# Modulation product with the weights stationary and the conditioning columns moving

## The edit

The four 128 x 128 column blocks of a chunk become the stationary operand, for each of the eight row blocks, and the two conditioning columns become the moving operand. The result is columns already: 4 x 2 columns of a PSUM bank. VectorE adds the bias straight from there. The copy by ScalarE and the "modT" groups, with the buffer between them, are gone, so the plan has twelve groups fewer.

```diff
--- before.py
+++ after.py
@@ -65,9 +65,7 @@
 def psum_plan():
 
     g = [("vec", 0, "dve"), ("vec", 1, "dve")]
-    for c in range(4):
-        g += [("mod", c, "act")] + ([("modT", c - 1, "dve")] if c else [])
-    g += [("modT", 3, "dve")]
+    g += [("mod", c, "dve") for c in range(4)]
     g += [("hT", f, "dve") for f in range(KT)]
     g += [("xrnn", j, "act") for j in range(KT)]
     g += [("qlat", t, "dve") for t in range(NT)] + [("kvlat", t, "dve") for t in range(NT)]
@@ -75,7 +73,7 @@
         g += [("lru", (n, s), "act") for s in range(2)]
         if n % 2 == 1:
 
-            g += [("mod", 4 + n // 2, "act"), ("modT", 4 + n // 2, "dve")]
+            g += [("mod", 4 + n // 2, "dve")]
     g += [("qlT", f, "act") for f in range(3)] + [("ckvT", f, "act") for f in range(2)]
     for n in range(8):
         if n < 3:
@@ -208,7 +206,6 @@
         at_qlT = take(3 * NTOK)
         qlT = view(at_qlT, 3, NTOK)
         pT = view(at_qlT, 2, NTOK)
-        mrow = [view(at_qlT + 512 * b, 512)[0:2] for b in range(2)]
         scratch = [view(at_qlT + 512 * b, 512) for b in range(2)]
         lgT = view(at_qln, NTOK)[0:NR]
         at_ckvT = take(2 * 512)
@@ -640,10 +637,6 @@
                     act.activation(hi, whole, ACT.Copy).then_inc(hi_made["act"], 1)
                 if who == "act":
                     act.wait_ge(filled, n + 1)
-                if kind == "mod":
-                    if which >= 2:
-                        act.wait_ge(filled, done("modT", which - 2))
-                    act.activation(mrow[which % 2], b[0:2, :], ACT.Copy).then_inc(freed["act"], 1)
                 if kind == "xrnn":
                     j = which
                     if j >= 2:
@@ -1018,7 +1011,7 @@
                         dve.tensor_copy(ones_r, ones).then_inc(exact_ready, 1)
                         dve.tensor_copy(upper_r, upper).then_inc(exact_ready, 1)
                         softplus_cols()
-                elif kind == "modT":
+                elif kind == "mod":
                     c4 = 4 * which
                     pv = b[:, 0:8].rearrange("p (j c) -> p j c", c=2)
                     for c in range(2):
@@ -1289,12 +1282,9 @@
                     if which == 0:
                         pe.wait_ge(silu_ready, 1)
                     w = weights(("mod", which))
-                    for f in range(KT):
-                        mm = pe.matmul(b[0:2, :], silu_c[:, f, :], w[:, f, :], start=(f == 0), stop=(f == KT - 1))
-                elif kind == "modT":
-                    pe.wait_ge(*out_of("mod", which))
                     for jb in range(4):
-                        mm = pe.transpose(b[:, 2 * jb:2 * jb + 2], mrow[which % 2][:, P * jb:P * jb + P], ident[0:2, 0:2])
+                        for f in range(KT):
+                            mm = pe.matmul(b[:, 2 * jb:2 * jb + 2], w[:, f, P * jb:P * jb + P], silu_c[:, f, :], start=(f == 0), stop=(f == KT - 1))
                 elif kind == "h2T":
                     t, half = which
                     pe.wait_ge(xs_ready, NT + t + 1)
```

## What the kernel has to compute

```python
def modulation(cond, w_mod, b_mod):          # cond (1, 1024), w_mod (1024, 6144)
    m = jax.nn.silu(cond) @ w_mod + b_mod
    return [t[:, None, :] for t in jnp.split(m, 6, axis=-1)]

sh1, sc1, g1, sh2, sc2, g2 = modulation(cond, lw['w_mod'], lw['b_mod'])
h = rms_norm(x, lw['norm1_g']) * (1.0 + sc1) + sh1
mix = token_mixer(h, ...)                    # RG-LRU, attention, merge
x = x + g1 * mix
h = rms_norm(x, lw['norm2_g']) * (1.0 + sc2) + sh2
return x + g2 * hier_moe(h, lw)              # 16 experts
```

## Where the time went without the edit

| | before |
|---|---|
| time, median of 3 runs (lowest to highest) | 925.63 us (925.39 to 925.86) |
| span of the profiled execution | 922.8 us |
| TensorE busy | 855.7 us (93%) |
| VectorE busy | 603.0 us (65%) |
| ScalarE busy | 466.2 us (51%) |
| GpSimd busy | 105.0 us (11%) |
| products of the "mod" groups (L1293) | 192 records, 87.0 us, 607 ns mean |
| transposes of the "modT" groups (L1297) | 48 records, 4.6 us |

### Its profile

The page is one execution under the profiler, slowest core; times in us unless marked ns, Lnnn a source line. Parts: engine busy times, 40 slices in busy tenths (PEclk is TensorE's granted clock), DMA queues, the critical chain, the costliest instruction groups (busy, mean ns, idle before and its releaser), DMA issues.

```text
span 922.8 us, 11410 instructions
## 1 busy us (share of the span) xinstructions
PE 855.7 (93%) x3804; PEld 577.5 (63%) x3804; DVE 603.0 (65%) x1043; ACT 466.2 (51%) x679; POOL 105.0 (11%) x66
## 2 busy tenths in 40 slices
PE   4879999998998899999989769999999999999995
PEld 0145552224554465699977657878787878787873
DVE  0344326677665634343186579898989898989897
ACT  0201146774553333413342448585858585858581
POOL 6000000000002900136563100000000000000000
PEclk9999999999999999999999979999999999999998
DMA  9942255533205002022450518696969686968661
GB/s 263 391 168 92 91 191 195 209 116 122 92 0 183 0 3 90 1 92 92 162 197 8 183 29 331 216 335 214 331 214 327 223 330 214 331 217 328 219 234 68
DMA packets 72879, 163.81 MB, mean 178 GB/s; under 512 B 2088, under 2 KB 4752, under 8 KB 72848
## 3 DMA queue, kind: packets, MB, share of 16 engines
q1 hardware_dynamic: 70656, 159.65, 48.6%
q0 software_dynamic: 688, 1.57, 0.9%
q10 hardware_dynamic: 1504, 2.19, 0.7%
HBM read 161.67 MB, written 1.73 MB: 177 GB/s over the span
## 4 chain that ended last, share of the span: by engine, by line
PE 54%; DVE 2%; POOL 1%; DMA 1%; ACT 1%; issue 0%; DVEq 0%; ACTq 0%
PE bank L1471 10%; PE bank L1472 10%; PE bank L1473 10%; PE bank L1449 5%; PE bank L1272 4%; PE bank L1274 4%; PE bank L1273 4%; PE bank L1509 2%; PE bank L1508 2%; DVE mem L847 1%; POOL ring_r L572 1%; PE bank L1325 1%; DMA mem<-in_w_out 1%; PE bank L1457 1%; PE bank L1407 1%; PE bank L1479 1%
## 5 line engine op out<-in xcount | busy, mean ns | idle before, releaser
L847 DVE TENSOR_TENSOR w_lo<-mem,w_hi 128x1024 fp32r<-128x1024 f32 x192 | 229.4, 1219 | 27.7 <-ACT w_hi L794 26.9
L794 ACT ACTIVATE w_hi<-mem 128x1024 fp32r<-128x1024 f32 x192 | 198.2, 1056 | 52.2 <-PE bank L1473 51.5
L1325 PE MATMUL bank<-mem 128*128 128x384 f32 x384 | 131.6, 500 | 7.3 <-DVE mem L852 4.6
L847 DVE TENSOR_TENSOR mem<-mem 128x128 f32<-128x128 f32 (+10 forms) x160 | 94.8, 598 | 51.1 <-ACT mem L674 22.9
L1325 PEld LDWEIGHTS bank<-mem 128*128 128x128 f32 x384 | 73.7, 196 | 57.8 <-issue 4.8
L1471 PE MATMUL bank<-w_hi,xe_hi 128*96 128x512 f32 x256 | 101.4, 396 | 0.0
L1473 PE MATMUL bank<-w_hi,xe_lo 128*96 128x512 f32 x256 | 100.5, 393 | 0.0
L1472 PE MATMUL bank<-w_lo,xe_hi 128*96 128x512 f32 x256 | 100.4, 392 | 0.0
L1293 PE MATMUL bank<-mem 128*2 128x512 f32 x192 | 87.0, 607 | 3.8 <-DVE mem L851 2.5
L572 POOL TENSOR_TENSOR ring_r<-mem,ring_r 128x1024 fp32r<-128x1024 f32 x28 | 71.0, 2563 | 109.6 <-ACT ring_r L640 109.2
L1293 PEld LDWEIGHTS bank<-mem 128*2 128x2 f32 x192 | 15.6, 86 | 69.5 <-issue 60.7
(11 more groups left out here) (213 smaller groups left out, 1390.5 us busy)
## 6 DMA issues: line engine op xcount, KB each, us to landing
mem<-in_exp_w SPq DMA_DIRECT2D x48, 2048.0 KB, 8.8
mem<-in_w_mod SPq DMA_DIRECT2D x12, 2048.0 KB, 8.0
mem<-in_w_in SPq DMA_DIRECT2D x8, 2048.0 KB, 7.8
mem<-in_w_o_rnn SPq DMA_DIRECT2D x2, 2048.0 KB, 10.9
mem<-in_w_out SPq DMA_DIRECT2D x2, 2048.0 KB, 7.8
mem<-in_w_o_mla SPq DMA_DIRECT2D x1, 2048.0 KB, 7.5
mem<-in_w_in SPq DMA_DIRECT2D x1, 1536.0 KB, 13.1
out<-mem ACTq DMA_DIRECT2D x3, 512.0 KB, 2.7
```

Of the source, the lines that this page charges most:

```text
L794: act.activation(w_hi[p % PRING], piece_of(p), ACT.Copy).then_inc(hi_ready, 1)
L847: return dve.tensor_tensor(out, a, b, op, **kw)
L1325: mm = pe.matmul(b[:, 0:NTOK], w[:, f, P * (which % 4):P * (which % 4) + P], hT[:, f, :], start=(f == 0), stop=(f == KT - 1))
```

## On the chip

The edit cost 5.5% of the run time.

The change made the kernel slower: 977.27 us (972.78 to 979.81, 4 runs) against 925.51 us of the kernel before in the same comparison (923.82 to 925.86), a ratio of 1.0548 with a 95% interval of 1.0511 to 1.0585. The span of the profiled execution is 977.6 us.

What follows compares the result with a forecast made beforehand. The prediction took TensorE to bound the kernel where the change acts. About 1 us saved at the start and 7 us in the RG-LRU stage made 8 us less, 917.5 us, with a range of 911 to 988.

Steps and rivals of the forecast that it cites:

- TensorE bounds the stretches where the change acts: At the modulation chunks: TensorE is the bound, ScalarE and VectorE have slack; a pair of RG-LRU products and one chunk repeat every 10.89 us.
- A 128-column load sets the pace, 111 ns a record, a chunk 7.1 us: In each turned chunk: 64 loads at 111 ns take 7.1 us in place of 8.10, saving 1.0.
- the sum: Whole kernel: the savings at the start and in the RG-LRU stage make 8 us less, 917.5 us; chance of faster 0.49.
- The row behind the 111 ns: L1449 as nearest row for the turned chunks: 48 loads of 128 columns under 192 moving columns in 5.34 us.
- Seven of eight chunks of the RG-LRU stage save 1 us each: RG-LRU stage: seven chunks count, 7 us; the last lies behind the last RG-LRU product, where VectorE's tail releases TensorE.
- 1 us saved at the start: First four chunks: chunk 0 hides under a transfer, the others give about 1 us at the start of the hT transposes.
- The way to the other side: the stream doesn't raise the clock: All turned chunks: clock stays at 1.2 GHz, 222 ns a record, 14.2 us a chunk, some 985 us; chance of slower 0.44.
- The sign given for it: First chunk of before: half pace, 14 records in 7.99 us against 16 in 7.03, until TensorE had worked some microseconds.
- The choice between the two: Whole kernel: faster 0.49, within 0.2% 0.07, slower 0.44; the low clock held nearly as likely as the 917.5 us.

## Looking back

### Why the prediction was wrong

The main cause of the outcome is TensorE's clock. The stream of weight loads with two moving columns each ran at 1.2 GHz: 256 such records took 213 ns each at the start, and in the RG-LRU stage the granted clock fell from 1.00 to 0.50 within a chunk. The same kernel with the two columns repeated to 128, with the same instructions and loads, showed 1.00 there and took 919.93 us instead of 977.27.

The starts of four events on TensorE and the end of the span, in us, read from the traces of five kernels, give the account. "64 columns" and "128 columns" are the kernel after with its two moving columns repeated to that many; in the last kernel only the eight chunks of the RG-LRU stage are turned, and the first four are as before.

| event | before | after | 64 columns | 128 columns | RG-LRU stage alone turned |
|---|---|---|---|---|---|
| hT transposes | 49.84 | 68.94 | 69.03 | 52.95 | 51.71 |
| first RG-LRU record | 127.23 | 147.89 | 147.88 | 131.47 | 129.09 |
| first record behind the stage | 214.28 | 270.32 | 225.74 | 209.39 | 249.81 |
| first product behind VectorE's tail | 223.06 | 277.66 | 235.63 | 219.22 | 257.25 |
| end of the span | 922.8 | 977.6 | 934.8 | 918.0 | 955.1 |

After against before: 20.7 us later at the first RG-LRU record (147.89 - 127.23), 35.4 us more in the stage (122.43 against 87.05), 1.4 us less behind it, and 0.2 us in all the rest. That is 54.8 us between the two profiled executions; the medians are 51.8 us apart.

Step by step:

- **TensorE bounds the stretches where the change acts.** Right for the kernel after: it is busy without a gap in the first four chunks, and what a chunk of the RG-LRU stage gained or lost moved the stage. At full clock it isn't so at the start, where the kernel with 128 columns waits for the transfers of chunks 1 and 2 (1.88 and 3.28 us).
- **A 128-column load sets the pace, 111 ns a record, a chunk 7.1 us.** The size was right and its condition wrong. At full clock, with 64 or 128 moving columns, a chunk takes 7.09 and 7.15 us. With two columns the clock isn't full. This step failed: "Moving columns cost nothing now; loads set the pace" took the pace of full clock from a row in which 192 columns moved per load, and put the clock's price at nothing in the sum. What the step put at 111 ns measured 213 ns for 256 records in a row at the start. The row behind the 111 ns is also of another kind: it holds products of operands rounded to fp32r, 48 products in 48 records, while a float32 product has two records. That float32 loads at full clock have the same pace was not known from it.
- **Seven of eight chunks of the RG-LRU stage save 1 us each.** Right at full clock only: with 128 columns the period is 9.74 us against 10.89, so 1.15 less. From a chunk to the RG-LRU records behind it are 7.15 us against 8.10, and from these to the next chunk 2.59 against 2.79. The stage takes 77.92 us against 87.05, 9.1 less, and 1.05 of that is given back in the wait for VectorE behind it (9.83 us from the stage's end to the product behind the wait, against 8.78), which leaves 8.1 against the 7 forecast.
- **1 us saved at the start.** Not found, and the prediction doesn't work this term out. With 128 columns the hT transposes start 3.1 us later than before. Chunk 2 waits for its transfer until 35.73 us, where it started at 34.44 before, and the clock isn't full behind that wait (0.82). At 111 ns a record the two chunks left would end at 49.9 us (an estimate), level with the 49.84 of before and no gain. A fall of the clock behind a wait of this kind also came up where the first four chunks were as before (a chunk of 8.72 us in place of 7.03), so one execution each doesn't tell how much of the 3.1 us belongs to the turned form.
- **The way to the other side: the stream doesn't raise the clock.** The mechanism was as named at the start, and in the RG-LRU stage it took the other form, a clock that was full and fell. The prices were near: the first four chunks were to end at 71 us and ended at 69, because the prediction doubled 111 ns to 222 and the pace was 213; a pair of the stage was to grow by 4 to 9 us and grew by 4.7 (15.63 against 10.89). But the 985 us of that way isn't worked out. Its own terms, 21 and 28 to 63 us on top of 925.6, add up to 975 to 1010 us, and 977.27 lies at their low end. The sign given for it, a first chunk of before at half pace with 14 records in 7.99 us, is read loosely: that is 571 ns a record against 439 and mixes two paces. The half pace stands in the loads of that chunk, 0.85 us apart up to 19.09 us and 0.43 us from 19.64 us on.
- **The choice between the two.** 0.49 for faster and 0.44 for slower is close to a coin toss, and that 911 to 988 us held the measured time owes to a range that covered both ways, not to the sum. The prediction said itself that no row of before shows a stream of loads with almost nothing moving; so the full clock of its other rows was no evidence for this one, as the sum took it to be.

On the clock, the page "TensorE: Matmul & The Clock Gate" of the Trainium skill (Part 1, "What's actually happening") says that the gate is set by how busy the engine has been. The busy time of the profile doesn't show this here: matmuls (PE) and loads (PEld) were both busy in 54.60 of the 54.60 us of the first four chunks, and the records stayed at 213 ns. The same page of the Trainium skill (section "LDWEIGHTS (loading the stationary operand)") gives the ns of a load as its columns over 1.2, by which a load of 128 columns takes 107 ns (an estimate from the page's formula). Measured here was a pace of 111 ns a record at full clock and 213 ns at 1.2 GHz, with a latency of 190 to 192 ns for one load at full clock; the measured pace is the one to use.

### What to carry to other kernels

Making the large operand stationary replaces moving columns by weight loads. Here a stream that was nearly all loads left TensorE at 1.2 GHz and took the work between the chunks down with it: eight records that the change doesn't touch took up to 5.49 us in place of 2.86. Before such a turn, look for a row in which loads dominate, and where there is none, measure the chunk by itself. If the turned form is wanted, more moving columns can be nearly free while they hide under the loads. In the kernel before, 512 moving columns took 439 ns (7.03 us for 16 records), so 128 take some 110 ns (an estimate), as long as a load; 128 repeated columns cost 7.15 us a chunk against 7.09 with 64, and bought the clock, 919.93 against 977.27 us. Against the kernel before that is a gain of 0.6%.

### What the runs showed of the hardware that was not expected

- The same chunks ran at either level of the clock. With 64 moving columns per load, the start, which begins at the low pace, stayed there for all of its 256 records (54.88 us), while the same chunks in the RG-LRU stage, entered at full clock, kept it (7.25 us for 64 records, granted clock 1.00). Whether the clock at the entry makes the difference, or the eight RG-LRU records with 386 moving columns between the chunks, no run separates. With two columns the clock neither rose at the start nor stayed up in the stage. With 128 it rose within the first chunk and stayed up in the stage, and in these chunks it fell once, behind a wait of 3.28 us.
- The granted clock of the profile isn't to be trusted ahead of its first fall. In the kernel after, the first four chunks show 1.00 at a pace of 213 ns, though 20 records in 2 us go with 1.00 later on:

```profile
14.30:68.90 54.60, 54.60 (x256) 54.60 (x257) 7.76 (x37) 4.81 (x8) 1.71 (x2) 1.00 0.75 261
```

  The kernel before has the same sign: its first loads come 0.85 us apart and the later ones 0.43, with a granted clock of 1.00 for both. Where the two differ, the pace of records of one form decides.
- A float32 record with a 128-column load takes 213 ns at the low clock and 111 ns at the full one, so a little more than half. The 111 ns were the same with 64 moving columns and, in the rounded products of the experts in the kernel before, with 192.
